# A hybrid decoder block on 8 cores: merge tiles inside the last GLA chain, down chunks tile by tile with an interleaved last chain, affine work on ScalarE, and a lag of three attention steps

### What is the reference?

```
proj = x @ w_in                        # GLA q,k,v,r, low-rank gate; FoX q,k,v,forget; gates ma, mb
y_gla = GLA(q, k, v, log_a) normed, * silu(gr), @ w_branch_gla      # 4 heads, dk 256, dv 512
y_fox = FoX attention (8 heads of 128, causal, log-forget bias) @ w_branch_fox
x = layer_norm(ALPHA * x + (sigmoid(ma) * y_gla + sigmoid(mb) * y_fox) @ w_out)
g = causal_dwconv(x @ w_gate, width 3)                              # D_FF = 5632
x = layer_norm(ALPHA * x + (gelu(g) * (x @ w_up)) @ w_down)
x = x + sigmoid(x @ w_ple_gate) * (p @ w_ple_proj)                  # p has 256 features
```

### Which lines change?

The last GLA chain is interleaved with 15 merge tiles (ma, mb and bf, five each), with the panels and the FoX output loaded earlier; the gates keep five buffers instead of two. The x tiles of the output projection have eight buffers instead of three. The layer norms' affine step moves from GpSimd to ScalarE. Four gate and up chunks instead of two run on token tiles 0 and 1 before tile 2, and the sums of tile 2 are read after the first gate tiles. The intermediate of the MLP is laid out token tile by token tile. The last two chunks of the down stage go token tile by token tile, and the norms of tile 0 run beside them; the embedding's panels have six buffers in the space of tiles that are done. The value products of attention follow three steps behind their scores instead of two. Some waits for small constants move to their first use.

```diff
@@ -24,7 +24,7 @@
...
 
 
...
@@ -366,24 +368,27 @@
...
-    T1 = [r.get([128, TT]) for _ in range(2)]
-    T2 = [r.get([128, TT]) for _ in range(2)]
+    SA = [r.get([128, TT]) for _ in range(5)]
+    SB_ = [r.get([128, TT]) for _ in range(4)]
+    SB_.append(Region(XP_R.off + 94304, 98304 - 94304).get([128, TT]))
...
+    XF = [r.get([128, TT]) for _ in range(4)]
     SQ = [r.get([128, TT]) for _ in range(2)]
     MU, VR = r.get([128, TT]), r.get([128, TT])
...
+    for o, n in OUTT:
+        r = Region(S1AT_R.off + 44 * o, 44 * n)
...
@@ -426,6 +441,9 @@
...
+    xf_in = [Sig(b, "xf_in%d" % i, "sp") for i in range(8)]
 
     turns = []
...
         pe.wait_ge(*ready)
+        pe.wait_ge("const in", "wlr")
...
-        pe.wait_ge("const in", "wlr")
-        pe.wait_ge("const in", "ident")
-        pe.wait_ge("consts set")
         for qt in range(3):
             pe.wait_ge("xo in", qt)
...
@@ -854,33 +872,46 @@
...
-                run(pe_chain(h))
+                def first_merge():
+                    for w in ("ma", "mb", "bf"):
+                        for n in range(5):
+                            yield from pe_merge(D3, w, n // 3, n % 3)
+                together(first_merge(), 50, pe_chain(h), 20)
 
     D8 = (0, 1, 2, 3, 4, 5, 6, 7)
 
+    def pe_merge(banks, w, dch, qt):
+
+        pe.wait_ge("w in", w, dch)
+        i = b.take_bank(banks, w, dch, qt)
+        if w == "bg" and dch == 0:
+            for t in range(3 * qt, 3 * qt + 3):
+                pe.wait_ge("free", "OX", 3, t)
+        if w == "bf":
+            pe.wait_ge("of in")
+        p = PC[b.slot_of("pc", w, dch)]
+        kc = 8 if w == "bf" else DC
+        for dc in range(kc):
+            if w == "bg":
+                rhs = OG[dc // 4][:, dc % 4, qt * TT:(qt + 1) * TT]
+            elif w == "bf":
+                rhs = OF[:, dc, qt * TT:(qt + 1) * TT]
+            else:
+                rhs = xo(dc, qt)
+            m = nc.tensor.matmul(ps[i][:, 0:TT], lhsT=p[:, dc * 128:(dc + 1) * 128], rhs=rhs, start=(dc == 0), stop=(dc == kc - 1))
+            if dc < kc - 1 and dc % 4 == 3:
+                yield
+        m.then_inc(*is_full(i))
+        turn(w, dch, qt)
+        alias(("w used", w, dch), "full", w, dch, qt)
+        yield
+
...
-                            rhs = xo(dc, qt)
-                        m = nc.tensor.matmul(ps[i][:, 0:TT], lhsT=p[:, dc * 128:(dc + 1) * 128], rhs=rhs, start=(dc == 0), stop=(dc == kc - 1))
-                    m.then_inc(*is_full(i))
-                    turn(w, dch, qt)
-                    alias(("w used", w, dch), "full", w, dch, qt)
+        for n in range(5):
+            run(pe_merge(D8, "bg", n // 3, n % 3))
...
-                    if dch == 1:
+                    if dch == 2:
                         pe_stats(1, qt - 1, AS[(qt - 1) % 2], AQ[(qt - 1) % 2], TT)
-                    if dch > 1:
-                        turn("norm", 1, qt - 1, dch - 2)
-                    if dch == DC - 1:
-                        turn("norm", 1, qt - 1, 14)
-                        turn("norm", 1, qt - 1, 15)
+                    if dch > 2:
+                        for k in range((dch - 3) * 16 // 13, (dch - 2) * 16 // 13):
+                            turn("norm", 1, qt - 1, k)
 
     def x1b(dc, qt, skip=0):
         return X1b[:, qt, dc * TT + skip:(dc + 1) * TT]
...
         k = 0
-        for fc in range(2):
+        for fc in range(NF):
             for f in (pe_gate, pe_up):
                 for qt in range(2):
                     f(fc, qt)
-                    for _ in range(2):
-                        turn("norm", 1, 2, k)
+                    if k:
+                        turn("norm", 1, 2, k - 1)
+                    elif qt:
+                        pe_stats(1, 2, AS[0], AQ[0], TT)
+                    if qt or k:
                         k += 1
                 if f is pe_gate:
                     turn("conv", fc, 0, 682)
-        assert k == DC
-        for fc in range(2):
+        turn("norm", 1, 2, DC - 2)
+        turn("norm", 1, 2, DC - 1)
+        for fc in range(NF):
             pe_gate(fc, 2)
             turn("conv", fc, 682, 1024)
             pe_up(fc, 2)
-        for fc in range(2, FC):
+        assert k - 1 == DC - 2
+        for fc in range(NF, FC):
             for qt in range(3):
                 pe_gate(fc, qt)
...
     def hb(fc, lo, n):
...
+            turn("dn", dch, qt)
+            alias(("w used", "d", dch, 1), "full", "dn", dch, qt)
+        elif qt == 2 and dch < DC - 2:
+            m.then_inc(pv_done.sem, pv_done.tick(("w used", "d", dch, 0)))
 
     def tensor_down():
-        for dch in range(DC):
+        for dch in range(DC - 2):
             banks = [b.take_bank(D8, "dn", dch, qt) for qt in range(3)]
             for hf in range(2):
-                pe.wait_ge("w in", "d", dch, hf)
-                p = PD[b.slot_of("pd", "d", dch, hf)]
-                for qt, (o, n) in enumerate(OUTT):
...
-                        m.then_inc(*is_full(banks[qt]))
-                        turn("dn", dch, qt)
-                        alias(("w used", "d", dch, 1), "full", "dn", dch, qt)
-                    elif qt == 2:
-                        m.then_inc(pv_done.sem, pv_done.tick(("w used", "d", dch, 0)))
+                for qt in range(3):
+                    pe_down(dch, hf, qt, banks[qt])
+        for n, (dch, qt) in enumerate(order_dn[-6:]):
+            bank = b.take_bank(D8, "dn", dch, qt)
+            for hf in range(2):
+                pe_down(dch, hf, qt, bank)
+            if n in (2, 4):
+                o, w = OUTT[qt - 1]
+                pe_stats(2, qt - 1, AS2[:, o:o + w], AQ2[:, o:o + w], w)
+            if n == 2:
+                turn("LN", 2, 0)
+            if n > 1:
+                for k in range((n - 2) * 4, (n - 1) * 4):
+                    turn("norm", 2, 0, k)
 
     def pe_ple(dch, qt):
         o, n = OUTT[qt]
...
-        for qt in range(3):
-            o, n = OUTT[qt]
-            pe_stats(2, qt, AS2[:, o:o + n], AQ2[:, o:o + n], n)
-        turn("LN", 2, 0)
-        for dc in range(DC):
-            turn("norm", 2, 0, dc)
         turn("LN", 2, 1)
-        turn("LN", 2, 2)
+        for dc in range(4):
+            turn("norm", 2, 1, dc)
         for qt in range(3):
             for dch in range(6):
                 pe_ple(dch, qt)
-                if qt < 2:
+                if qt == 0 and dch == 1:
+                    o, n = OUTT[2]
+                    pe_stats(2, 2, AS2[:, o:o + n], AQ2[:, o:o + n], n)
+                    turn("LN", 2, 2)
+                if qt == 0:
+                    for dc in range(4 + dch * 2, 6 + dch * 2):
+                        turn("norm", 2, 1, dc)
+                if qt == 1:
                     for dc in range(dch * 3, min(dch * 3 + 3, DC)):
-                        turn("norm", 2, qt + 1, dc)
+                        turn("norm", 2, 2, dc)
         for dch in range(6, DC):
...
                 i = b.bank(*item)
                 act.wait_ge("full", *item)
-                if n > 1:
-                    act.wait_ge("free", "bg" if what == "ma" else "bf", (n - 2) // 3, (n - 2) % 3)
-                nc.scalar.activation(out=(SA if what == "ma" else SB_)[n % 2], in_=ps[i][:, 0:TT], func=AF.Sigmoid, scale=1.0,
+                if n > 4:
+                    act.wait_ge("MG", (n - 5) // 3, (n - 5) % 3)
...
+                    for k in ([dc - 1] if dc else []) + ([dc] if dc == DC - 1 else []):
+                        act.wait_ge("X1b", 1, qt, k)
+                        nc.scalar.activation(out=RT[qt % 2][:, k, :], in_=RT[qt % 2][:, k, :], func=AF.Identity, scale=ln1g[:, k:k + 1],
+                                             bias=ln1b[:, k:k + 1]).then_inc(act_out.sem, act_out.tick(("affine", 1, qt, k)))
...
                 dve.wait_ge("full", *item)
-                g = "ma" if what == "bg" else "mb"
-                dve.wait_ge("free", g, dch, qt)
-                t_, s_ = (T1, SA) if what == "bg" else (T2, SB_)
-                if n > 1:
-                    dve.wait_ge("MG", (n - 2) // 3, (n - 2) % 3)
-                nc.vector.tensor_tensor(out=t_[n % 2], in0=ps[i][:, 0:TT], in1=s_[n % 2], op=ALU.mult).then_inc(*is_free(*item))
-                if what == "bf":
+                dve.wait_ge("free", "ma" if what == "bg" else "mb", dch, qt)
+                s_ = (SA if what == "bg" else SB_)[n % 5]
+                nc.vector.tensor_tensor(out=s_, in0=ps[i][:, 0:TT], in1=s_, op=ALU.mult).then_inc(*is_free(*item))
...
+                    nc.vector.tensor_tensor(out=MG[:, qt, dch * TT:(dch + 1) * TT], in0=SA[n % 5], in1=SB_[n % 5], op=ALU.add).then_inc(
                         dve_out.sem, dve_out.tick(("MG", dch, qt)))
             elif what == "wo":
                 dch, qt = it
...
-                nc.vector.scalar_tensor_tensor(out=RT[qt % 2][:, dch, :], in0=XF[n % 3], scalar=ALPHA, in1=ps[i][:, 0:TT], op0=ALU.mult,
```

(160 more changed lines are left out.)

74 lines of the change are left out of this document (25 added, 49 removed).

### Where does the old version spend its time?

One profiled execution on the slowest core, in us unless ns is written; L12 is line 12 of the kernel. 1 busy time (PEld: TensorE's weight loads), 2 busy tenths in 40 slices (PEclk: granted clock), 3 DMA queues, 4 the chain that ended last, 5 costly groups with the idle time before them and its releaser, 6 DMA issues.

```text
span 3564.4 us, 59553 instructions; the slowest of 8 cores (3544.4 to 3564.4 us)
## 1 busy us (share of the span) xinstructions
PE 3232.6 (91%) x21878; PEld 2040.0 (57%) x21878; DVE 1302.7 (37%) x2159; ACT 1121.2 (31%) x2063; POOL 413.9 (12%) x604
## 2 busy tenths in 40 slices
PE   7898999999998899989969999947999999999759
PEld 4443566666664345555536666624666666666436
DVE  1245456666664103243121111454333333100353
ACT  2345455555557115244221111322111111100232
POOL 1000000000010000000001010752000000133420
PEclk9999999999999999999969999968999999999879
DMA  9511111111154417222045542588444443355524
GB/s 162 94 39 36 32 27 28 28 28 22 27 94 75 86 39 119 36 48 48 1 91 88 103 84 51 116 120 101 73 78 75 74 78 69 65 101 107 91 56 112
DMA packets 88171, 249.70 MB, mean 70 GB/s; under 512 B 11032, under 2 KB 45304, under 8 KB 85456
## 3 DMA queue, kind: packets, MB, share of 16 engines
q0 software_dynamic: 44736, 190.75, 31.9%
q1 hardware_dynamic: 43152, 55.15, 6.6%
HBM read 411.10 MB, written 25.32 MB: 122 GB/s over the span
## 4 chain that ended last, share of the span: by engine, by line
PE 78%; DMA 8%; DVE 5%; ACT 4%; issue 4%; POOL 1%; DVEq 0%; SPq 0%; ACTq 0%; POOLq 0%
PE ps L463 14%; PE ps L880 11%; PE ps L981 9%; PE ps L926 9%; PE ps L937 8%; PE ps L713 7%; PE ps L495 5%; PE ps L732 4%; DMA arena<-xo 4%; PE ps L650 3%; PE ps L996 3%; PE ps L675 3%; DVE arena L1780 1%; DMA arena<-xn 1%; DMA kh_d<-arena 1%
## 5 line engine op out<-in xcount | busy, mean ns | idle before, releaser
L463 PE MATMUL ps<-arena 128*128 128x342 bf16 (+1 forms) x3456 | 708.3, 344 | 19.5 <-DVE arena L1520 7.6
L463 PEld LDWEIGHTS ps<-arena 128*128 128x128 bf16 x3456 | 331.7, 99 | 276.0 <-issue 44.7
L880 PE MATMUL ps<-arena 128*128 128x342 bf16 x2688 | 398.8, 311 | 21.9 <-DMA arena<-wma 11.0
L1166 ACT ACTIVATE arena<-ps,arena 128x342 bf16<-128x342 f32 (+1 forms) x648 | 339.2, 545 | 247.4 <-PE ps L675 232.0
L880 PEld LDWEIGHTS ps<-arena 128*128 128x128 bf16 x2688 | 262.8, 98 | 157.8 <-issue 22.7
L926 PE MATMUL ps<-arena 128*128 128x342 bf16 x2112 | 320.3, 310 | 20.8 <-ACT arena L1314 20.8
L937 PE MATMUL ps<-arena 128*128 128x342 bf16 (+1 forms) x2112 | 316.9, 308 | 0.0
L1400 DVE TENSOR_TENSOR arena<-arena 128x684 f32<-128x684 f32 (+1 forms) x296 | 256.2, 865 | 149.0 <-ACT arena L1166 146.2
L981 PE MATMUL ps<-arena 128*128 128x342 bf16 (+1 forms) x2112 | 305.8, 307 | 0.0
L926 PEld LDWEIGHTS ps<-arena 128*128 128x128 bf16 x2112 | 206.7, 98 | 127.5 <-issue 21.7
L713 PE MATMUL ps<-arena 128*114 128x512 bf16 x1152 | 266.4, 384 | 2.4 <-DMA arena<-wv 2.4
(11 more groups left out here) (185 smaller groups left out, 3169.0 us busy)
## 6 DMA issues: line engine op xcount, KB each, us to landing
arena<-wg POOLq DMA_DIRECT2D x44, 512.0 KB, 6.2
arena<-wu POOLq DMA_DIRECT2D x44, 512.0 KB, 6.0
arena<-wd POOLq DMA_DIRECT2D x32, 704.0 KB, 7.3
arena<-wfox POOLq DMA_DIRECT2D x24, 512.0 KB, 5.1
arena<-xp POOLq DMA_DIRECT2D x6, 2048.0 KB, 51.6
arena<-xn POOLq DMA_DIRECT2D x24, 512.0 KB, 45.0
arena<-wv POOLq DMA_DIRECT2D x5, 2048.0 KB, 16.0
arena<-xo SPq DMA_DIRECT2D x48, 171.0 KB, 3.7
```

The lines of the kernel that those rows point to most:

```text
L463: m = nc.tensor.matmul(ps[i][:, 0:n], lhsT=w[:, dc * 128:(dc + 1) * 128], rhs=src(dc), start=(dc == 0), stop=(dc == DC - 1))
L880: m = nc.tensor.matmul(ps[i][:, 0:TT], lhsT=p[:, dc * 128:(dc + 1) * 128], rhs=rhs, start=(dc == 0), stop=(dc == kc - 1))
L1166: nc.scalar.activation(out=p[0:m_, :], in_=ps[i][0:m_, 0:TT], func=AF.Exp, scale=SCL, bias=bias[0:m_, :]).then_inc(*is_free(*item))
```

### How long did it take before?

| what | value |
| --- | --- |
| median time of 3 runs | 3583.61 us |
| profiled execution, time and span | 3565.41 us, 3564.4 us |
| TensorE (PE) busy | 3232.6 us, 91% |
| VectorE, ScalarE, GpSimd busy | 1302.7, 1121.2, 413.9 us |
| granted clock of the 8 cores | 0.957 to 0.962 |
| DMA share of the chain that ended last | 8% |
| FoX value matmuls (L675) | 720, busy 217.5 us, idle before them 0.0 |
| FoX score matmuls (L650) | 720, busy 218.0 us, idle before them 33.3 us, mostly for ScalarE's exponentials (L1166) |

### What was expected?

The prediction took TensorE, busy for 91% of the span, to set the end, so only its idle time or low clock could pay. Savings of 50, 73 and 50 us summed to 173: 3583.6 - 173, about 3411 us, between 3370 and 3455.

### Faster or slower?

New time over old: 0.9679, so faster.

The changed kernel has a median of 3478.07 us, the kernel before one of 3588.89 us. The ratio of the executions compared is 0.9679, with a 95% interval of 0.9635 to 0.9722. The kernel is faster by 3.2%, and slower than the predicted range of 3370 to 3455 us. The profiled execution took 3471.5 us, with spans of 3441.1 to 3470.4 us by core. (Some executions show one die at a lower clock; they are left out of the ratios and of every comparison of stages.)

The account below looks back on a forecast made before the run.

Parts of the forecast that it names:

- three places: Last GLA chain with merge, output projection, and tail after down: about 50, 73 and 50 us saved.
- The last chain and the merge: Around the last GLA chain: earlier FoX reload and 200 merge matmuls inside the chain save 26.6 + 29 - 5, about 50 us.
- The 26.6 us taken for this wait: After the last GLA chain: TensorE was said to wait 26.56 us for the FoX output's reload, all of it saved.
- the chain may stretch by 5 us: Last GLA chain: interleaving 200 merge matmuls, worth 29 us, was allowed to lengthen it by 5 us.
- The projection and the MLP: From the merge's end to the steady gate panels: 87 us of waiting, less 14 for new waits, saves 73 us.
- the helpers: Output projection: eight x buffers, affine on ScalarE and four leading gate chunks should remove most of 87 us of waiting.
- new waits may cost 14 us: Output projection and first gate tiles: 14 us allowed against 87 us of waiting, leaving 73 us saved.
- The last stage: The tail from down's end to the kernel's end, 205.5 us with 59.0 us of waits for normalized tiles: 50 us saved.
- the allowance of 25 us for late weights and the third tile's norms: Tail: panels and projection weights arriving about down's end, and lagging last-tile norms, were allowed 25 us, leaving 50 us saved.
- The lag of three steps: Attention's value products: priced at nothing, because the row taken for them (L675) showed 0.0 idle time.
- The way to slower named in the prediction: Denser stretches: clock 0.64 over a further 400 us of matmuls loses 225 us, ending near 3635 us; slower had chance 0.015.

Follow-up runs that it names:

- the experiments in the order of the table: Six runs, each against the changed kernel: lag of two; last chain alone; few saved x bytes; last-stage product behind norms; affine on GpSimd; three x buffers. Ratios 0.9653 to 0.9808.

### Why the direction was right and the time was not

The forecast was 3411 us, between 3370 and 3455: 173 us gained in three places, and nothing from the lag. Measured were 3478.07 us. The main cause of the gain is that TensorE waits less in three stages that hold the same matmuls. By medians of the eight cores the stretch from the merge's end to down fell from 818.5 to 773 us, the stretch from the last attention score to the merge's end from 1070.5 to 1036 us, and the attention from 903.5 to 875 us. The main cause of the miss is the last stage: it was to give 50 us and gave 10, because the order of work on ScalarE and VectorE there, which the change kept, paces the norms. With that order changed too, the stage gave 39.5 us. The miss would have been larger still but for 28.5 us from the lag, which the forecast had at nothing.

**The last chain and the merge: forecast 50 us, measured 34.** That the reload of the FoX output would leave TensorE's path was right: with the chain run alone and only the loads early, some 25 us were gained. The 26.6 us taken for this wait were the reload's piece of the chain that ended last; TensorE itself had waited 22.0 us, half of it for a merge panel:

```profile
PE ps L880 <- DMA arena<-wma: 11.0, 1, 11.0
PE ps L880 <- DMA arena<-of_d: 10.3, 1, 10.3
...
PE ps L880 <- DMA arena<-wbg: 0.7, 1, 0.7
```

The step that failed is "the chain may stretch by 5 us". The chain grew from 45 us (1765 to 1810) to 62 us (1757.5 to 1819.5), and run alone in the changed kernel it took 45 us again. The sum counted TensorE's work and not ScalarE's. The gates' sigmoids stand between the logarithms and exponentials of the chain's norm, and ScalarE loads another table each time. ScalarE's instructions in the chain after the change:

```profile
L1345 ACT ACT_TABLE_LOAD x8 | 10.3, 1283 | 1.2 <-PE ps L901 1.1
L1331 ACT ACT_TABLE_LOAD x8 | 10.3, 1283 | 0.6
...
L1345 ACT ACTIVATE arena<-ps,arena 128x342 f32<-128x342 f32 x10 | 5.4, 544 | 0.1
```

In the same stretch before there was one load. The 15 more are 19 us on the engine that the serial chain passes through, against 17 us by which it grew. The page "ScalarE: Activation LUTs" of the Trainium skill, section "What ACT_TABLE_LOAD costs", gives about 1283 ns for the load, which the trace shows, and about 1380 ns more for a drain at every switch, which it does not: the load at 1778.45 us starts 0.03 us after the activation before it has ended, and the next activation 0.01 us after the load.

```profile
1778.13 0.29 ACT L1334 ACTIVATE arena<-arena 114x1 f32<-114x1 f32 x1
1778.45 1.28 ACT L1345 ACT_TABLE_LOAD   x1
1779.74 0.55 ACT L1345 ACTIVATE arena<-ps,arena 128x342 f32<-128x342 f32 x1
```

That the table loads set the growth is a reading of the trace and not shown; a kernel without them was not run.

**The projection and the MLP: forecast 73 us, measured 46.** That more x buffers would help was right. With three buffers instead of eight the stretch took 801 us, so the other five alone are worth 28 us. The affine on ScalarE was counted among the helpers and did nothing: with it put back on GpSimd the stretch took 775.5 us and the kernel 3473.84 us against 3478.07. The step that failed is "new waits may cost 14 us". The matmuls of the stretch need 734 us at the full rate, so 39 of the 773 us stayed. On the core shown TensorE waited 31.1 us for norms in front of the first gate tiles, and its mean clock in the 83 us around those waits was 0.77. Before the change that wait was:

```profile
PE ps L926 <- ACT arena L1314: 20.8, 1, 20.8
```

Two things are shown. First, TensorE finishes the projection in 115 us, while the same x tiles, the saves of the normalized x and the gate panels still have to move; with few of the saved bytes written the stretch took 761 us, 12 us less. Second, VectorE's own work sits close behind. Its norm instructions in the stretch around the projection of the changed kernel:

```profile
L1845 DVE TENSOR_TENSOR arena<-arena 128x342 f32<-128x342 f32 x32 | 32.8, 1024 | 3.7 <-DVE arena L1843 0.5
...
L1843 DVE TENSOR_TENSOR arena<-arena 128x342 f32<-128x342 f32 x32 | 23.8, 745 | 1.5 <-ACT arena L1363 1.5
```

The same two in the last stage, where GpSimd does nothing:

```profile
L1845 DVE TENSOR_TENSOR arena<-arena 128x342 f32<-128x342 f32 x24 | 12.4, 516 | 2.5
L1843 DVE TENSOR_TENSOR arena<-arena 128x342 f32<-128x342 f32 x24 | 12.2, 508 | 0.0
```

Beside GpSimd's sums the multiply takes twice as long. The DMA traffic is hardly the reason: with few of the saved bytes written the multiply still took 994 ns. The page "SBUF — State Buffer" of the Trainium skill, section "SBUF: two separate sides", says that a VectorE instruction with two SBUF inputs and a GpSimd one that reads SBUF hold a shared pair of ports in turn, each for the whole instruction; the doubled multiply agrees. Of the 39 us over the matmuls the saved bytes made 12. That the sums make the other 27 is not shown: a kernel without them was not run.

**The last stage: forecast 50 us, measured 10, less 6 that down grew by.** The step that failed is the allowance of 25 us for late weights and the third tile's norms: it had the wrong size and, in the weights, the wrong cause. TensorE waited 7.0, 23.9 and 21.9 us, 52.8 us in all, each time for normalized tiles and never for weights. A round of three norms, on the changed kernel's timeline (PE rows left out):

```profile
3338.98 0.53 ACT L1416 ACTIVATE arena<-ps,arena 128x342 f32<-128x342 f32 x1
3339.68 0.52 DVE L1894 TENSOR_TENSOR arena<-ps,arena 128x342 f32<-128x342 f32 x1 [2.01 <-ACT arena L1416]
3340.30 0.52 DVE L1897 TENSOR_TENSOR arena<-arena 128x342 f32<-128x342 f32 x1
...
3340.73 0.51 DVE L1843 TENSOR_TENSOR arena<-arena 128x342 f32<-128x342 f32 x1
...
3341.96 0.67 ACT L1377 ACTIVATE arena<-arena 128x342 bf16<-128x342 f32 x1 [2.44 <-DVE arena L1845]
...
3344.79 0.66 ACT L1381 ACTIVATE arena<-arena 128x342 f32<-128x342 f32 x1
3345.35 0.52 ACT L1416 ACTIVATE arena<-ps,arena 128x342 f32<-128x342 f32 x1
```

Both engines work in order. VectorE stands idle for 2.0 us until the sigmoid (L1416), which sits behind ScalarE's norm work. ScalarE then stands idle for 2.4 us until VectorE has done the product (L1894), the add (L1897) and one more norm. Neither is full, and a round takes 6.37 us (3338.98 to 3345.35). In the kernel before the round was 5.87 us (sigmoids at 3436.85 and 3442.72). So the change started the first tile's norms earlier and did not quicken the second's and third's. With nothing changed but the product's place behind the norms the last stage took 159.0 us instead of 188.5 us, the products of VectorE following one another after 4.2 to 4.4 us. That is 39.5 us less than before the change: near the forecast, by a step that the change does not contain. Of the 6 us in down 2.3 are the four statistics products that moved into it, and TensorE's busy time in the same 2112 matmuls rose from 305.8 to 309.5 us; why is open.

**The lag of three steps: forecast nothing, measured 28.5 us.** The step that failed is a reading: the row with no idle time was taken for the value products and is that of the scores. The value products had waited 33.3 us for ScalarE's exponentials, and with the lag of three 12.9 us. With the lag of two put back alone the attention took 903 us again.

**The first stage: not in the sum, 17 us lost in the profiled execution.** It comes from the clock and not from the code, as told below.

The terms add up. Forecast was 50 + 73 + 50, 173 us. The stages give 28.5 + 34 + 46 - 6 + 10 - 17, 95.5 us, and the profiled executions differ by 94 us. The medians differ by 110.8 us, near the 112.5 us that the stages give without the first. The four executions behind the median of before took 3583 us or more. Others of that kernel at 3582 to 3587 us had a mean clock of 0.950 to 0.952 on their slowest core, against 0.957 to 0.959 at 3565 to 3568 us, so they seem to have lost the same 17 us; that is not shown by a trace. The way to slower named in the prediction, a lower clock in the denser stretches, did not come: between 2385 and 3265 us the granted clock was 1.00.

### What carries over to other kernels?

When work is put beside a serial chain, add up the chain's other engines too: on ScalarE a sigmoid between logarithms cost two table loads, here 1.283 us each. When a stage waits for norms, write down the round between two in-order engines and ask which instruction of one stands behind what it does not need; moving one kind of turn gave 29.5 us here. And before a row prices a term, find its line in the code: two neighbouring matmul lines, taken for one another, cost this forecast 28.5 us.

### What was not expected of the hardware?

In the first stage some cores were granted less clock in some executions. Core 0 between 120 and 200 us, first in the changed kernel and then with the last chain alone, which has the same code up to there:

```profile
120.00:200.00 80.00, 78.80 (x419) 39.18 (x428) 27.85 (x47) 29.94 (x46) 0.00 (x0) 0.80 0.19 41
```

```profile
120.00:200.00 80.00, 79.98 (x540) 42.47 (x539) 30.53 (x49) 33.09 (x51) 0.00 (x0) 0.99 0.21 47
```

At 0.80, between the two levels of 1.2 and 2.4 GHz, 419 matmuls ran in the time of 540. The first score matmul then came at 269 to 275 us instead of 251 to 255. Six of eight cores had it in the changed kernel's profile, none in the profile of before, and four, none, two, none, six and two in the experiments in the order of the table. Each time it had both or neither of cores 0 and 1, 2 and 3, 4 and 5, 6 and 7. What sets it is open. It is 17 us, as large as two of the terms that were argued over, so stages had to be compared with stages.
